# Decode step on eight cores: cached-key products one key unit later, their first gathers later too

## The edit

The products with chunk c are issued after key unit 14 + c instead of 13 + c, and the last chunk after the loop, directly behind the one before. The first eight gathers wait until units 0 to 12 are split, instead of 0 to 9. ScalarE's and VectorE's programs are not touched.

```diff
-            pool.wait_ge(S["wl_ready"], U_OM + 1)
+            pool.wait_ge(S["wl_ready"], U_KF)
             for g in range(CACHE_SLOTS):
                 keys_in(g)
...
                 if u == U_KF + 3:
                     pe.wait_ge(S["q_act"], 2)
                     turn_own(2, 3)
-                cache_keys(u - U_KF)
+                if u > U_KF:
+                    cache_keys(u - 1 - U_KF)
+            cache_keys(CHUNKS - 1)
```

## The program it belongs to

```
# h = rmsnorm(x) @ w_in, split into q, k, v, gates of both groups
k_past = k_pool[page_table]                      # 32 pages, gathered
s = concat([einsum('bqhd,bkhd->bhqk', q, k_past) + bias,   # new queries, cached keys
            einsum('bqhd,bkhd->bhqk', q, k_new) + bias], -1)
p = softmax(s)
o = p[..., :P] @ v_past + p[..., P:] @ v_new
```

## Where the time went without the edit

| | |
|---|---|
| median of 3 runs | 335.9 us (331.4 to 335.97) |
| profiled execution, its own time | 334.66 us |
| its span, slowest core (core 1) | 332.9 us |
| spans of the eight cores | 324.4 to 332.9 us |
| granted clock by core | 0.984 to 0.993 |
| PE busy | 305.4 us, 92% |
| DVE busy | 208.4 us, 63% |
| ACT busy | 167.5 us, 50% |
| POOL busy | 81.5 us, 24% |
| gathers of key pages (L493) | 32, mean 1115 ns each |

### Its profile

How to read it: one execution, slowest core, us unless ns; L and a number is a source line. 1 busy time by engine, 2 the same in 40 slices (tenths; PEclk the granted TensorE clock), 3 DMA queues, 4 the chain that set the end, 5 groups by cost and what they waited for, 6 DMA issues and landing times.

```text
span 332.9 us, 5037 instructions; the slowest of 8 cores (324.4 to 332.9 us)
## 1 busy us (share of the span) xinstructions
PE 305.4 (92%) x1946; PEld 206.4 (62%) x1946; DVE 208.4 (63%) x353; ACT 167.5 (50%) x246; POOL 81.5 (24%) x93
## 2 busy tenths in 40 slices
PE   0787698999999999999999999997999999999991
PEld 0655375888888577765666675663655555555660
DVE  2656774389973322246422326677798888888884
ACT  4747682722341162233120233475877777777772
POOL 4100088567550520021555455000000000000000
PEclk9999998999999999999999999998999999999997
DMA  5699879965587430037783586699999999999701
GB/s 139 203 286 333 252 244 277 362 187 149 183 264 281 144 90 0 0 96 238 266 287 128 159 229 189 186 303 343 318 335 342 326 315 350 318 341 323 303 0 35
DMA packets 22711, 75.94 MB, mean 228 GB/s; under 512 B 3357, under 2 KB 3901, under 8 KB 22680
## 3 DMA queue, kind: packets, MB, share of 16 engines
q1 hardware_dynamic: 16528, 57.80, 52.9%
q0 software_dynamic: 5632, 17.56, 17.2%
q10 hardware_dynamic: 528, 0.26, 0.3%
HBM read 74.43 MB, written 1.18 MB: 227 GB/s over the span
## 4 chain that ended last, share of the span: by engine, by line
PE 80%; DMA 9%; DVE 4%; ACT 2%; issue 2%; SPq 1%; POOL 1%; ACTq 0%; DVEq 0%; POOLq 0%
PE PS L1251 22%; PE PS L1252 20%; PE PS L1253 20%; DMA arena<-in_w_mix 3%; DMA arena<-in_x 3%; PE PS L1453 3%; PE PS L1354 3%; DMA arena<-in_K,row_of 3%; PE PS L1519 2%; DVE w_lo L800 2%; POOL arena L493 1%; PE PS L1440 1%; PE PS L1530 1%; PE PS L1350 1%; ACT w_hi L549 1%
## 5 line engine op out<-in xcount | busy, mean ns | idle before, releaser
L800 DVE TENSOR_TENSOR w_lo<-arena,w_hi 128x1024 fp32r<-128x1024 f32 (+1 forms) x103 | 121.8, 1217 | 35.2 <-ACT w_hi L549 34.4
L549 ACT CAST w_hi<-arena 128x1024 fp32r<-128x1024 f32 (+1 forms) x103 | 104.1, 1044 | 28.0 <-PE PS L1253 17.5
L1251 PE MATMUL PS<-h_hi,w_hi 128*128 128x260 f32 (+1 forms) x144 | 43.1, 299 | 10.4 <-DVE w_lo L800 8.1
L1251 PE MATMUL PS<-w_hi,h_hi 128*128 128x512 f32 (+2 forms) x104 | 44.3, 426 | 5.8 <-DVE w_lo L800 5.8
L526 POOL DMA_INDIRECT arena<-in_V,row_of x32 | 31.8, 995 | 70.9 <-PE PS L1453 30.6
L493 POOL DMA_INDIRECT arena<-in_K,row_of x32 | 35.7, 1115 | 38.6 <-DVE w_lo L800 19.8
L1251 PE MATMUL PS<-w_hi,xn_hi 128*72 128x512 f32 x104 | 42.4, 408 | 2.1 <-DVE xn_lo L1211 2.1
L1252 PE MATMUL PS<-h_lo,w_hi 128*128 128x260 f32 (+1 forms) x144 | 41.9, 291 | 0.0
L1253 PE MATMUL PS<-h_hi,w_lo 128*128 128x260 f32 (+1 forms) x144 | 41.8, 290 | 0.0
L1252 PE MATMUL PS<-w_lo,xn_hi 128*72 128x512 f32 x104 | 41.6, 400 | 0.0
L1253 PE MATMUL PS<-w_hi,xn_lo 128*72 128x512 f32 x104 | 41.6, 400 | 0.0
(11 more groups left out here) (304 smaller groups left out, 386.8 us busy)
## 6 DMA issues: line engine op xcount, KB each, us to landing
arena<-in_w_ff SPq DMA_DIRECT2D x66, 512.0 KB, 18.5
arena<-in_w_mix SPq DMA_DIRECT2D x36, 512.0 KB, 9.0
arena<-in_x SPq DMA_DIRECT2D x3, 520.0 KB, 10.4
arena<-in_x SPq DMA_DIRECT2D x2, 260.0 KB
arena<-in_K,row_of POOLq DMA_INDIRECT x32
arena<-in_V,row_of POOLq DMA_INDIRECT x32
wide<-in_wide SPq DMA_DIRECT2D x1, 372.0 KB, 7.5
arena<-in_w_mix SPq DMA_DIRECT2D x1, 288.0 KB
```

The source lines that it names most:

```text
L549: a.copy(w_hi[u % SPLIT][:, 0:n], raw[RAW_SLOT[u]][:, 0:n]).then_inc(S["wh_ready"], 1)
L800: v.tensor_tensor(w_lo[u % SPLIT][:, 0:n], raw[RAW_SLOT[u]][:, 0:n], w_hi[u % SPLIT][:, 0:n].bitcast(F32), ALU.subtract).then_inc(S["wl_re ...
L1251: mm(out, st_hi, mv_hi, start=first, stop=False)
```

## Timing with the edit

The edit cost 2.3% of the run time.

| | before | after |
|---|---|---|
| median, us | 335.63 (331.4 to 335.97) | 343.22 (340.82 to 343.8) |
| ratio, 95% interval | | 1.0234 (1.016 to 1.0308) |
| span of the profiled execution, slowest core | 332.9 (core 1) | 341.4 (core 1) |
| spans of the eight cores | 324.4 to 332.9 | 334.7 to 341.4 |
| granted clock by core | 0.984 to 0.993 | 0.970 to 0.993 |

What follows compares the result with a forecast made beforehand. TensorE was taken as the bound, with VectorE, in order behind it, becoming a second. Terms: -3.5 + 6.9 + 2 = +5.4 us, about +6 with the page wait; +5 was taken, giving 341 us, range 335 to 346.5.

Steps and rivals of the forecast that it cites:

- Saving at chunk 0: TensorE at chunk 0: the idle wait for pages and the slow columns after it go, saving 3.5 us on this core.
- Waits for key outputs: TensorE waits for late key outputs: 1.3 us at unit 16, 3.7 at unit 18, about 1.9 more at unit 19; 6.9 us.
- the third: TensorE at unit 19: a further wait of about 1.9 us for the key output of unit 17.
- The lower clock: TensorE after each pause: matmuls may run at the lower clock, about 2 us in all, partly absorbed by the next wait.
- The wait for the last pages: Chunks 6 and 7 back to back: the last four pages have one unit less to come, 0 to 2 us of waiting.
- That the work behind shifts as a whole: TensorE's work behind this stage follows and moves as a whole; no separate size given.
- The strongest way to be faster: ScalarE and VectorE catch up inside the units, only the saved page wait remains: 332.5 us; faster by over 2% had 0.04.
- within 2%: Whole kernel: time within 2% of before, chance 0.61; slower by over 2% had 0.35.

## Review

### Why the prediction was right in direction and short in size

**Outcome and main cause.** The kernel went from 335.63 to 343.22 us, 7.6 us or 2.3% slower. TensorE's products with the cached keys were moved one key unit later, but ScalarE's copies of the scores and VectorE's maxima of them were left where they stood in those engines' own instruction order. So VectorE stood idle 4.94 us for chunk 0's scores and 4.08 us for chunk 2's, where it had waited 0.68 and 1.07 us before. Behind the first wait stood ScalarE's gate work and the rounding and split of a weight unit, behind the second about 8 us of VectorE's gate work and a split, and TensorE got the key outputs that it needs late: it stood idle 1.54 us before unit 16 and 3.79 us before unit 18, 5.3 to 5.5 us in all on each of the eight cores, and its matmuls ran at the lower clock for a while behind each pause. Moving copies and maxima one step later as well, and nothing else, took the time to 337.49 us, 5.7 us less. Moving the last chunk's products on top of that behind the first three quarters of the first value tile took it to 333.91 us, another 3.6 us less: that was the wait for the last four pages, with the slow matmuls behind it. What is left, 333.91 against 336.41 us for the kernel before beside it (ratio 0.994, 0.9897 to 0.9984), is a small gain; chunk 0's page wait is nearly gone there (0 to 0.65 us), but no run gave the gain of that alone. These three steps add up to 343.22 - 336.41 = 6.8 us by the way they are formed. The 0.8 us between 6.8 and 7.6 us is the difference of the two medians of the kernel before, and no part of the account is known better than that.

**Saving at chunk 0, forecast 3.5 us: right in kind, too large.** The 1.50 us wait and the slow products went. On core 1 that is 1.50 us of idle time and 2.3 - 1.4 = 0.9 us in the chunk, about 2.4 us. The forecast also counted the slow matmuls of key unit 14, which stood behind the wait. They went too, but the unit took 7.0 us before and 7.2 us after: it now has two gaps of 0.23 and 0.46 us, for which the profile shows no releaser, so their cause stays open. About 2.3 us was saved. Where TensorE had arrived without a page wait before, there was nothing to save.

**Waits for key outputs, forecast 1.3, 3.7 and 1.9 us at units 16, 18 and 19: the first two right, the third hardly came.** Measured were 1.54 and 3.79 us. The forecast took both from intervals of the trace before alone: how long after a chunk's end the key output ended, less the time that TensorE now leaves. The third should have read 20.2 - 18.5 = 1.7 us by its own numbers, a slip of 0.2 us. Unit 19 waited for nothing on six cores and 0.15 us on the other two, because unit 18, slow after its pause, took 7.53 us in place of 5.95 us and gave VectorE nearly the missing time. The Trainium skill, PSUM — Partial Sum Buffer, Engine vs sequencer instructions, says that "ScalarE/VectorE/GpSimdE queues are strict FIFO". The trace agrees: unit 16's matmuls ended at 77.1 us, and its key output, which waits for nothing else in the program, ran at 89.08 us, behind the gate work.

**The lower clock, forecast about 2 us in all: the term that was missed most.** Each of the two long pauses for key outputs cost 1.6 us (7.53 against 5.94 us for the same 48 matmuls). The forecast had no such cost behind the page wait, and there too TensorE ran slowly: on core 1 the first six value matmuls took 2.76 us, where six at the later 0.23 us take 1.4 us, and the last chunk's eight products took 1.34 us in place of 1.06 us. That makes 4.8 us, 1.6 us of which took the place of unit 19's wait. The granted clock was 0.83 and 0.81 in the stretches with a pause (68 to 78 us, 89 to 98 us) and 1.00 between them (78 to 89 us). These are means of the two levels, 1.2 and 2.4 GHz: the starts of 260-column matmuls are 0.22 us apart at first and 0.12 us later. The Trainium skill, TensorE: Matmul & The Clock Gate, What's actually happening, names the same two states for a cold and a warm array; those starts agree.

**The wait for the last pages, forecast 0 to 2 us: right in kind, too small.** It was 2.93 us on core 1 and 1.2 to 2.9 us on all cores. The last two chunks run back to back, so one unit less lies between chunk 5, whose end frees the slots, and the last chunk. On core 1 chunk 5 ended at 106.3 us. GpSimd issued the four gathers 1.2 us apart and began the last at 110.26 us, and its page had landed 6.12 us later: 10.1 us from the end of chunk 5, of which TensorE left 7.4 us. The forecast had the issues but no measured landing time, though the trace before held one: chunk 0's last page took 8.65 us to land, there beside more traffic.

**That the work behind shifts as a whole: held within a microsecond.** On core 1, 7.9 us were lost when the value units began, and the spans differ by 8.5 us.

**The strongest way to be faster, 332.5 us if ScalarE and VectorE catch up inside the units: did not happen.** They did not catch up by themselves. With their work moved too and the last chunk moved, the kernel took 333.91 us, a gain of 2.5 us beside its own kernel before, where 3.5 us was named. Some cores still wait there for key outputs, 2.2 us on one core whose VectorE waited for no scores; whether that holds back the slowest core is not shown.

**The sum and the chances.** +5 us was forecast and +7.6 us measured, inside the range of 335 to 346.5 us. The total came nearer than its terms. On core 1, from the first key unit to the first value matmuls, the terms measured -2.3 + 5.3 + 4.8 + 2.9 = +10.7 us, where the forecast had about +6 us. That the span grew by 8.5 us and the median by 7.6 us only is in part chance: a wait of 1.6 us for a weight split, ahead of the change, fell on core 1 in the kernel before and not in the changed one. The likeliest class of the forecast was "within 2%", and the ratio of 1.0234 belongs to the one that had 0.35; its interval, 1.016 to 1.0308, does not decide between the two. The misses on chunk 0, the clock and the landing ran the same way, and the missing third wait ran against them.

### What to carry to other kernels

When work on one engine is moved later, look at every engine that waits for it in program order, and at what stands behind that wait in its queue: the price is (time from the moved event to the end of the last needed item behind it) less (time until it is needed), and both can be read from the trace before. Then price each pause of TensorE with the matmuls at the lower clock behind it, here 1.6 us on a pause of 1.5 as of 3.8 us, pauses for data included. Where buffers are refilled on use, two uses moved next to each other take away the refill's time.

### What the runs showed that was not expected

- The cost of the slow matmuls did not grow with the pause: 1.59 us after 1.54 us of idle time, 1.58 us after 3.79 us.
- Slow matmuls can hide a wait: the third wait for a key output, 1.7 us by intervals, did not appear on core 1 after a unit that ran 1.6 us longer.
- Gathering the first pages later, with the products at their old place, lengthened the wait of chunk 0 from 0 to 2.7 us to 3.7 to 7.4 us. On cores 1, 3 and 4 the first gather stood 12.4 us ahead of TensorE's arrival at chunk 0 before and 8.8 us ahead then, 3.6 us less, and the waits grew by 4.3, 1.0 and 2.8 us. Why they grew so unequally was not tried. On core 7 the wait grew by 5.6 us, but that core had reached chunk 0 only 20.1 us after its first gather before, so the two are no pair.
